# A four-layer trunk on eight cores: the sample rows' last projection in a group of their own, their v computed feature by feature, and the first weight tile issued earlier

## The edit

The sample rows' v is projected with features on partitions: four groups of eight matmuls with 16 columns each into one buffer. ScalarE takes gelu and squares it, one fp32 matmul on a 128x128 matrix of ones sums both over the partitions, and VectorE finishes the sums, the mean, the root and the scaling in [128, 4, 16] tiles. The ninth block and the transposes are gone. In half 1 of the last layer the output projection of the sample rows is a group of its own of 64 matmuls with 16 columns, placed before the last tile, which now has 256 columns; VectorE adds the sample rows in two operations. The sums of squares there go to `side`, half of each tile's sums within the tile itself; the root of a tile comes after three of the next tile's additions instead of five. GpSimd scales all of the first two tiles and three of eight feature groups of the last one, which is stored in three pieces. At the start the load of `T_V` waits for the first modulation tile instead of the last parked one, and the next load, `T_A`, waits for the latter. The plan of buffers and counts, and the host's layout of v, follow suit.

```diff
@@ -59,7 +59,7 @@
 
 
 def blocks_of(h):
-    return [(b, 128, b * 128) for b in range(8)] + ([(8, NS, HALF)] if h == 1 else [])
+    return [(b, 128, b * 128) for b in range(8)]
 
 
 def batches_of(h):
...
@@ -100,7 +100,12 @@
 
 def on_gpsimd(ti, kc):
 
-    return ti == 0 or (ti == 1 and kc < KC // 2)
+    return ti < 2 or kc >= KC - 3
+
+
+def stores(h, ti):
+
+    return ((0, 2), (2, 5), (5, 8)) if (h, ti) == (1, len(TILES[1]) - 1) else ((0, 4), (4, 8))
 
 
 def share(i, n, items):
...
@@ -503,7 +516,7 @@
         self.part = self.over("part", [128, W], BF16, "vb", 6144)
         self.rstd = sb("rstd", [128, HW])
         self.v7 = self.over("v7", [128, W], F32, "rstd", 0)
-        self.vS = self.over("vS", [NS, W], F32, "rstd", 4 * W)
+        self.vS = self.over("vS", [128, 2, 4, NS], F32, "rstd", 4 * W)
         self.rings = {
             "bank": [self.es.enter_context(self.nc.psum_tensor("bk%d" % i, [128, 512], F32)) for i in range(RINGS["bank"])],
             "side": [self.es.enter_context(self.nc.psum_tensor("side", [128, 512], F32))],
...
@@ -579,6 +592,13 @@
                     for kc in range(KC):
                         ins = e.matmul(bk[0:rows, :], self.hT[:, kc, c0:c0 + rows], w[:, kc * 512:(kc + 1) * 512], start=kc == 0, stop=kc == KC - 1)
                     ins.then_inc(S["p_v"], 1)
+                if h == 1:
+                    bk = bank("p_vs", l)
+                    for m in range(4):
+                        for kc in range(KC):
+                            c = kc * 512 + m * 128
+                            ins = e.matmul(bk[:, m * NS:(m + 1) * NS], w[:, c:c + 128], self.hT[:, kc, HALF:HW], start=kc == 0, stop=kc == KC - 1)
+                    ins.then_inc(S["p_vs"], 1)
 
                 for m in range(4):
                     w = slot("m", l, h, T_A + m)
...
@@ -587,6 +607,10 @@
                         for c, kind in enumerate(("p_ag", "p_ah", "p_ac", "p_ab")):
                             bk = bank(kind, l, h, m, ti)
                             project(bk[:, 0:n], lambda kc: w[:, (kc * 4 + c) * 128:(kc * 4 + c + 1) * 128], c0, n).then_inc(S[kind], 1)
+                    if h == 1 and m == 1:
+                        bk = bank("p_vq", l)
+                        e.wait_ge(*at("vs_sq", l))
+                        e.matmul(bk[:, 0:8 * NS], self.onesF[:, :], self.vS[:, :, :, :].rearrange("p q a b -> p (q a b)"), start=True, stop=True).then_inc(S["p_vq"], 1)
                     if m == 1 and "A" in places:
                         ada(*places["A"])
 
...
@@ -598,14 +622,6 @@
                             ins = e.matmul(bk[hh * 64:(hh + 1) * 64, m * 128:(m + 1) * 128], self.ones[:, 0:64], self.wsT[:, 2 * m + hh, :],
                                            start=True, stop=True, tile_position=(0, hh * 64))
                     ins.then_inc(S["p_rs"], 1)
-
-                if h == 1:
-                    bk = bank("p_vt", l, ring="side")
-                    e.wait_ge(S["ident_in"], 16)
-                    e.wait_ge(*at("v_full", l, 8))
-                    for m in range(4):
-                        ins = e.transpose(bk[:, m * NS:(m + 1) * NS], self.vS[:, m * 128:(m + 1) * 128], self.ident[:, :])
-                    ins.then_inc(S["p_vt"], 1)
 
 
                 if (l, h) == (0, 0):
...
@@ -705,16 +721,26 @@
                             if q == 0:
                                 e.wait_ge(*at("mg", l, h, KC - 1, ti, 2))
                             for j in range(4 * q, 4 * q + 4):
-                                out_group(j, ti)
+                                out_group(j, ti, tiles[ti][1])
                     continue
                 for ti in range(len(tiles)):
                     e.wait_ge(*at("mg", l, h, KC - 1, ti, 2))
+                    if ti == len(tiles) - 1:
+                        bk = bank("p_ws")
+                        for j in range(KC):
+                            w = slot("m", l, h, T_WO + j // 4)
+                            for kc in range(KC):
+                                b = j % 4 * 8 + kc
+                                ins = e.matmul(bk[:, j * NS:(j + 1) * NS], w[:, b * 128:(b + 1) * 128], self.mg[:, kc, HALF:HW], start=kc == 0, stop=kc == KC - 1)
+                        ins.then_inc(S["p_ws"], 1)
                     for j in range(KC):
                         e.wait_ge(*landed("m", l, h, T_WO + j // 4))
-                        out_group(j, ti)
-                        if ti and j < 4:
-                            mean_square(nl, 1, ti - 1, (2 * j, 2 * j + 1), "bank")
-                mean_square(nl, 1, len(tiles) - 1, range(KC), "bank")
+                        out_group(j, ti, tiles[ti][2])
+                        if j == 5:
+                            mean_square(nl, 1, ti, range(4), "side")
+                        if ti and j < 2:
+                            mean_square(nl, 1, ti - 1, (2 * j + 4, 2 * j + 5), "side")
+                mean_square(nl, 1, len(tiles) - 1, range(4, KC), "side")
 
 
 
...
@@ -769,6 +797,11 @@
                     g = tile("tmp", "v", l, h, blk)
                     e.wait_ge(*at("p_v", l, h, blk))
                     e.activation(out=g[0:rows, :], in_=got("bank", "p_v", l, h, blk)[0:rows, :], func=AF.Gelu_apprx_tanh).then_inc(S["v_ge"], 1)
+                if h == 1:
+                    e.wait_ge(*at("p_vs", l))
+                    e.activation(out=self.vS[:, 0, :, :], in_=got("bank", "p_vs", l)[:, 0:4 * NS].rearrange("p (a b) -> p a b", a=4), func=AF.Gelu_apprx_tanh).then_inc(S["vs_ge"], 1)
+                    e.wait_ge(*at("vs_ge", l))
+                    e.activation(out=self.vS[:, 1, :, :], in_=self.vS[:, 0, :, :], func=AF.Square).then_inc(S["vs_sq"], 1)
 
 
                 for m in range(4):
...
@@ -843,8 +876,7 @@
                             square(nl, 1, ti, kc)
                         for kc in range(KC):
                             if on_gpsimd(ti, kc):
-                                if kc == 0:
-                                    e.wait_ge(*at("sq", nl, 1, ti, KC - 1))
+                                e.wait_ge(*at("sq", nl, 1, ti, KC - 1))
                                 c0, n, n_p = tiles[ti]
                                 x = self.xT[:, kc, HALF + c0:HALF + c0 + n]
                                 e.activation(out=x, in_=x, func=AF.Identity, bias=0.0, scale=self.col(O_FG + kc)).then_inc(S["xg"], 1)
...
@@ -886,7 +918,7 @@
             c0, n, n_p = TILES[h][ti]
             x, y, t = self.msb[:, 0:n], self.rstd[:, c0:c0 + n], self.nwb[:, 0:n]
             if piece == 0:
-                e.wait_ge(*(at("p_ms", l, h, ti) if ring == "side" and (l, h) != (0, 0) else at("p_sq", l, h, ti, KC - 1)))
+                e.wait_ge(*(at("p_sq", l, h, ti, KC - 1) if (l, h) in ((0, 0), (nl, 1)) else at("p_ms", l, h, ti)))
                 e.tensor_scalar(out=x, in0=got(ring, "p_ms", l, h, ti)[:, 0:n], scalar1=1.0 / D, scalar2=EPS,
                                 op0=ALU.mult, op1=ALU.add).then_inc(S["ms"], 1)
                 e.wait_ge(*at("ms", l, h, ti))
...
@@ -1005,9 +1038,33 @@
                             ins = e.tensor_scalar(out=self.vb[:, blk, :], in0=g[:, :], scalar1=mv[:, i, 0:1], scalar2=y[:, i:i + 1], op0=ALU.subtract, op1=ALU.mult)
                             ins.then_inc(S["vb"], 1)
                         if h == 1 and blk >= 7:
-                            o = self.v7 if blk == 7 else self.vS
-                            e.tensor_scalar(out=o[0:rows, :], in0=g[0:rows, :], scalar1=mv[0:rows, i, 0:1], scalar2=y[0:rows, i:i + 1], op0=ALU.subtract, op1=ALU.mult)
+                            e.tensor_scalar(out=self.v7[0:rows, :], in0=g[0:rows, :], scalar1=mv[0:rows, i, 0:1], scalar2=y[0:rows, i:i + 1], op0=ALU.subtract, op1=ALU.mult)
                     e.memset(sm[0:1, 60:61], 0.0).then_inc(S["v_n"], 1)
+                def samples_v():
+
+                    tmp = self.hs[:, :, :].rearrange("p a b -> p (a b)")
+                    mean, x, y, t = tmp[:, 0:NS], tmp[:, NS:2 * NS], tmp[:, 2 * NS:3 * NS], tmp[:, 3 * NS:4 * NS]
+                    v = self.vS[:, 0, :, :]
+                    row = lambda a: a.unsqueeze(1).broadcast_to([128, 4, NS])
+                    feature = lambda off: self.colsT[:, off + l * 4:off + l * 4 + 4].unsqueeze(2).broadcast_to([128, 4, NS])
+                    e.wait_ge(*at("p_vq", l))
+                    sums = got("bank", "p_vq", l)[:, 0:8 * NS].rearrange("p (q a b) -> p q b a", q=2, a=4)
+                    e.tensor_reduce(out=tmp[:, 0:2 * NS].rearrange("p (q b) -> p q b", q=2), in_=sums, axis=AX.X, op=ALU.add).then_inc(S["vs_st"], 1)
+                    e.wait_ge(*at("vs_st", l, 8))
+                    step(e.tensor_scalar(out=tmp[:, 0:2 * NS], in0=tmp[:, 0:2 * NS], scalar1=1.0 / W, scalar2=None, op0=ALU.mult), "d_samp")
+                    step(e.tensor_tensor(out=t, in0=mean, in1=mean, op=ALU.mult), "d_samp")
+                    step(e.scalar_tensor_tensor(out=x, in0=x, scalar=EPS, in1=t, op0=ALU.add, op1=ALU.subtract), "d_samp")
```

(89 more changed lines are left out.)

14 lines of the change are left out of this document (4 added, 10 removed).

## The computation

```python
mod = silu(c) @ w_ada + b_ada                  # shift, scale, gate
h = rmsnorm(x, norm_g) * (1 + scale) + shift
a_b, a_c, a_h, a_g, b_u, b_v, b_g, c_x, c_g, m_a, m_b, m_c = split(h @ w_in)
y_a = a_b * short_conv(a_c * a_h) * silu(a_g)
u = gelu(b_u)
v = layernorm(gelu(b_v), lnv_g, lnv_b)         # over 512 features; v is an output too
y_b = spatial_gate(u, v, sgu_w, sgu_b) * silu(b_g)   # a sample row: u * (v * w00 + b0)
y_c = (pool_matmul(c_x) + pool_b) * pool_scale * silu(c_g)
merged = sigmoid(m_a) * (y_a @ wb[0]) + sigmoid(m_b) * (y_b @ wb[1]) + sigmoid(m_c) * (y_c @ wb[2])
x = x + gate * (merged @ w_out)
```

## Where the time went without the edit

| what | value |
|---|---|
| time, median of 3 runs | 2386.66 us (lowest 2386.02) |
| time of the profiled execution | 2387.11 us |
| its span, slowest core (all cores 2381.8 to 2385.5) | 2385.3 us |
| PE busy | 2315.5 us (97%) |
| DVE busy | 1638.3 us (69%) |
| ACT busy | 844.0 us (35%) |
| POOL busy | 111.8 us (5%) |
| chain that ended last, by engine | PE 94%, DMA 3%, DVE 2%, issue 1% |
| mean granted TensorE clock, by core | 0.987 to 0.996 |
| HBM over the span | 175 GB/s |

### Profiler output for the unedited kernel

The page is one execution under the profiler, slowest core; times in us unless marked ns, Lnnn a source line. Parts: engine busy times, 40 slices in busy tenths (PEclk is TensorE's granted clock), DMA queues, the critical chain, the costliest instruction groups (busy, mean ns, idle before and its releaser), DMA issues.

```text
span 2385.3 us, 43749 instructions; the slowest of 8 cores (2381.8 to 2385.5 us)
## 1 busy us (share of the span) xinstructions
PE 2315.5 (97%) x14172; PEld 1291.4 (54%) x14172; DVE 1638.3 (69%) x3303; ACT 844.0 (35%) x1576; POOL 111.8 (5%) x203
## 2 busy tenths in 40 slices
PE   2999999999999999999999999999999999999996
PEld 1444446666644445666654444566664444466664
DVE  4675676866767667776677667776676756767776
ACT  3343233433324324343233333343333432334333
POOL 0000000000000000000000000000000000000001
PEclk6999999999999999999999999999999999999998
DMA  9964465754454355565444546455444433445452
GB/s 224 177 112 73 85 124 94 105 94 81 84 101 86 71 88 95 93 104 91 79 85 85 93 81 113 74 91 99 87 85 78 76 73 74 91 83 69 90 113 81
DMA packets 54412, 225.56 MB, mean 95 GB/s; under 512 B 14960, under 2 KB 22000, under 8 KB 30896
## 3 DMA queue, kind: packets, MB, share of 16 engines
q0 software_dynamic: 26928, 192.43, 47.4%
q1 hardware_dynamic: 27264, 30.35, 4.3%
HBM read 405.14 MB, written 12.00 MB: 175 GB/s over the span
## 4 chain that ended last, share of the span: by engine, by line
PE 94%; DMA 3%; DVE 2%; issue 1%; SPq 0%; ACT 0%; DVEq 0%; ACTq 0%; POOLq 0%
PE bk L530 64%; PE bk L680 14%; PE bk L698 9%; PE bk L580 5%; DMA sb_xT<-wa 2%; PE side L544 1%; PE bk L629 1%; PE bk L643 1%; DMA sb_slot<-wm 0%; DMA sb_slot<-wa 0%; DVE sb_nwb L877 0%; DVE sb_nwb L876 0%; DVE sb_rstd L878 0%; DVE sb_xT L927 0%; DVE sb_xT L1219 0%
## 5 line engine op out<-in xcount | busy, mean ns | idle before, releaser
L530 PE MATMUL bk<-sb_hT,sb_slot 128*128 128x512 bf16 (+2 forms) x8960 | 1658.6, 338 | 1.3 <-DVE sb_tmp L882 0.7
L530 PEld LDWEIGHTS bk<-sb_hT,sb_slot 128*128 128x128 bf16 x8960 | 872.8, 98 | 687.6 <-issue 5.9
L833 ACT ACTIVATE sb_tmp<-bk 128x512 f32<-128x512 f32 (+2 forms) x480 | 247.0, 515 | 695.3 <-PE bk L530 631.9
L1168 DVE SCALAR_TENSOR_TENSOR sb_tmp<-sb_tmp,bk 128x512 f32<-128x512 f32 (+2 forms) x480 | 277.4, 583 | 298.8 <-PE bk L680 257.0
L698 PE MATMUL bk<-sb_mg,sb_slot 128*128 128x512 bf16 (+2 forms) x1280 | 226.1, 338 | 1.1 <-DVE sb_msb L890 1.1
L698 PEld LDWEIGHTS bk<-sb_mg,sb_slot 128*128 128x128 bf16 x1280 | 125.1, 98 | 99.8 <-issue 1.3
L1261 POOL DMA_DIRECT2D sb_slot<-wm x160 | 85.7, 536 | 1933.3 <-PE bk L530 1402.7
L787 ACT ACTIVATE sb_tmp<-sb_zbuf,sb_colsT 128x512 f32<-128x512 f32 (+2 forms) x80 | 58.2, 728 | 227.6 <-DVE sb_zbuf L1027 227.6
L680 PE MATMUL bk<-sb_yA,sb_slot 128*128 128x384 bf16 (+2 forms) x640 | 137.8, 338 | 0.0
L680 PE MATMUL bk<-sb_yC,sb_slot 128*128 128x384 bf16 (+2 forms) x640 | 137.8, 338 | 0.0
L680 PE MATMUL bk<-sb_yB,sb_slot 128*128 128x384 bf16 (+2 forms) x640 | 137.8, 338 | 0.0
(11 more groups left out here) (124 smaller groups left out, 1652.5 us busy)
## 6 DMA issues: line engine op xcount, KB each, us to landing
sb_slot<-wm POOLq DMA_DIRECT2D x160, 1024.0 KB, 10.1
sb_slot<-wa POOLq DMA_DIRECT2D x22, 1024.0 KB, 9.4
sb_xT<-xp SPq DMA_DIRECT2D x2, 2048.0 KB, 13.1
sb_xT<-wa SPq DMA_DIRECT2D x2, 2048.0 KB, 31.4
yp<-sb_xT SPq DMA_DIRECT2D x4, 1024.0 KB, 10.0
sb_xT<-xp SPq DMA_DIRECT2D x2, 1536.0 KB, 29.4
yp<-sb_xT SPq DMA_DIRECT2D x4, 768.0 KB, 3.5
sb_lnv<-lnv SPq DMA_DIRECT2D x8, 256.0 KB, 13.2
```

Source lines behind the costliest of these rows:

```text
L530: ins = e.matmul(bk, weights(kc), self.hT[:, kc, c0:c0 + wd], start=kc == 0, stop=kc == KC - 1)
L833: e.activation(out=gt[:, 0:n], in_=got("bank", "p_gt", *k)[:, 0:n], func=AF.Tanh, scale=0.5).then_inc(S["gt"], 1)
L1168: e.scalar_tensor_tensor(out=gt[:, 0:n], in0=gt[:, 0:n], scalar=1.0, in1=got("bank", "p_br", *k)[:, 0:n], op0=ALU.add, op1=ALU.mult).then_ ...
```

## On the chip

New time over old: 1.008, so slower.

The kernel became slower: 2406.43 us (median of 4 runs, 2404.17 to 2407.26) against 2386.0 to 2388.1 us for the kernel before; the ratio is 1.008 with a 95% interval of 1.0065 to 1.0095, some 19 us. The prediction of 2378 us, and its range up to 2384 us, were wrong.

What follows compares the result with a forecast made beforehand. TensorE was taken to bound the kernel, PE busy 97% of the span, except at the start and in the last 20 us; 4 + 2.5 + 2.5 = 9 us off 2386.7 gave 2378 us, range 2371 to 2384 us.

Steps and rivals of the forecast that it cites:

- The work of TensorE in the layers: Samples' v in each layer: fewer wide matmuls and transposes, more narrow ones and an fp32 matmul; net 1.0 us, 4 us overall.
- Seven buffers stand between it and TensorE: In the layers: VectorE's samples chain grows some 4 us a layer, but seven buffers separate it from TensorE.
- The strongest case against my forecast: Layers and start: longer chain empties buffers, costing TensorE 3 us a layer; early load gains nothing; 2390 us, no own chance.
- The start: Before the first projection: T_V issued some 11 us earlier, parked tile delayed 1 to 2 us, 2.5 us gained.
- The end: Last 20 us, paced by VectorE: scalings and small sample operations saved, about half given back; 2.5 us gained.
- the 64 narrow matmuls and the new waits for sums: At the end: the matmuls (2 us) and waits give back about half of what VectorE saves.
- Three of the eight last scalings: At the end, after the last root: VectorE loses three of eight scalings, 1.3 of 3.39 us.
- The four scalings of the tile before: At the end, between last addition and last root: VectorE loses four scalings of 384 columns, 2.42 us.

## Afterwards

### Why the prediction was wrong

The change was forecast to save 9 us, 4 in the layers, 2.5 at the start and 2.5 at the end. It cost 19 us. The main cause is VectorE's longer work for the samples' v in half 1 of every layer: with 14 of its 18 small operations left out and everything else of the change kept, the kernel took 2390 us instead of 2406.4 us. The rest of the loss is at the start (2.8 us) and at the end (4.3 to 6.3 us, by core).

**The work of TensorE in the layers: right, and larger than forecast.** I put the cheaper projection, without transposes but with an fp32 product, at 1.0 us a layer. The projection of v became 1.1 us shorter. With the transposes gone (0.4 us) and the fp32 product added (0.2 us) some 1.4 us a layer were free: the kernel with 14 of VectorE's operations left out is 5.5 us shorter in these stages than the kernel before.

**"Seven buffers stand between it and TensorE": this step failed.** The forecast put the cost of VectorE's longer chain to TensorE at nothing, because TensorE can run ahead by seven PSUM buffers. I knew that VectorE's chain would grow by some 4 us a layer (5.4 us for 18 operations, where 1.4 us had stood, not counting small operations saved elsewhere) and took the buffers as the answer. Buffers absorb a delay only if the engine behind them catches up. In branch A of half 1 VectorE, when it is behind, needs some 12.7 us for each weight tile (978.35 to 991.02 us on core 0 of the changed kernel) and TensorE 14.1 us, so it regains some 1.4 us a tile, and two tiles are left before branch C asks for its results. A busy share of 69% for the span hid this: between 936.4 and 995 us of the kernel before, VectorE was busy 40.2 of 58.6 us, but much of the rest are pauses of 0.1 to 0.9 us within dependent steps, in which, as its instructions are ordered, it takes up nothing. So each layer lost 2.9 to 5.1 us to the chain on core 0. Cutting the chain in pieces of three operations, put between the tiles, left the time at 2407.66 us and moved the wait from branch A to the first product of branch C (10.0 us in four layers). Whether the small operations would cost less inside those pauses, no run shows. The strongest case against my forecast, which I named and gave little weight, was this one: it said 3 us of stalls for each layer.

Waits had a second price, which I had left out. Behind a wait of 1.9 us TensorE's granted clock was 0.52 for 2.8 us, which cost 1.3 us in that layer; on cores 0, 2 and 6 this happened in two of four layers, on cores 4 and 7 in one, on cores 1, 3 and 5 in none.

**The start: the mechanism was right, its size was not.** The early T_V was to take DMA time from the last parked tile, push it back by 1 to 2 us and leave a gain of 2.5 us. On core 3 the parked tile landed 7.5 us later, and the first projection, which follows it by about 7 us of casts, modulation and hT (the projections' input), started 2.8 us later over all kernels measured, not 2.5 us earlier. With the loads as before and all else changed the kernel took 2403 us instead of 2406.4. Before the change the DMA engines of that core were already busy 80% and more of nearly every 2 us between 2 and 44 us, so a load put in early takes its time from the loads beside it, and those were the ones that hT waits for.

**The end: three terms failed.** First, the 64 narrow matmuls and the new waits for sums were to take back about half of what VectorE saves. The matmuls took 1.8 us, as forecast (2 us), but the waits were put at nearly nothing. The half sum inside each tile waits for the square of an addition that VectorE makes only after a root of 5.6 us; TensorE waited 3.3 and 4.4 us there and ran at half clock for 2.6 and 3.3 us behind. With the half sum moved behind the eighth projection the kernel took 2399.7 to 2402.3 us instead of 2406.4 us. Second, I credited VectorE with the operations moved to GpSimd. Three of the eight last scalings had been priced at 1.3 us of gain; the five left took 3.65 us beside GpSimd, the eight alone 3.39 us. The four scalings of the tile before (2.42 us) were worth 1.3 us on the way to the last root, which then waited for the last sum of squares. And with GpSimd on a whole tile just before it, that root grew by some 2.4 us once the sums were late (four operations of about 1 us that take 0.30 to 0.44 us alone). Third, nothing was set down for GpSimd's own end: its DRAIN ends 7.7 us after its last operation, and since it now scales part of the last tile, every kernel with the changed end waits 1.4 to 2.2 us for it after the last store has landed. So even with the sums mended the end brought nothing: the kernel before with the changed end and late sums stood at a ratio of 1.0002.

The parts add up roughly: the v part 11 us by the kernel that takes it back, the start 2.8 us, the end 4.3 to 6.3 us by the stages of the cores, together 18 to 20 us.

### What to carry to other kernels

Before work is moved onto an engine that is not the bottleneck, compare its pace with the bottleneck's in that very stage: buffers carry a backlog only until the next result is needed, and putting the work in pieces between the tiles changes nothing if the stage has too little room there. In a chain of tiny dependent operations VectorE started one every 0.28 us with 16 columns and every 0.33 us with 64, so count them rather than their elements. A load issued earlier on DMA engines that are full is paid by the loads beside it; ask which of them the chain waits for. Work given to GpSimd in the last microseconds can hold the end of the program; look for its DRAIN behind the last store.

### What was unexpected of the hardware

VectorE and GpSimd were slowed by each other. With the changed end and late sums, a root step of 272 columns on VectorE took 1.04 us while GpSimd multiplied in SBUF, and 0.44 us just behind it; GpSimd's eight operations took 8.17 us beside these steps, 7.68 us where almost none of them fell in its stretch. The additions that read a PSUM buffer kept their time (0.48 us for 256 columns with GpSimd at work and without). The Trainium skill, page "SBUF — State Buffer", section "SBUF: two separate sides", says that the two engines share a pair of ports that is locked for a whole instruction, for VectorE when it has two inputs in SBUF or runs in a mode that uses both ports. By that, the trace agrees for the steps with two SBUF inputs and for the additions from PSUM; the slow integer step of 0.91 us has one input, and whether it ran in such a mode no run here shows. The integer step of the same form just before it took 0.33 us beside GpSimd, hardly more than the 0.30 us alone.

A wait of TensorE of 1.9 us was followed by 2.8 us at 1.2 GHz on some cores and layers and not on others with the same wait (three cores showed none in four layers). What decides it no run here tells.

GpSimd's DRAIN at the end of the program ended 7.7 us after its last operation in all eight kernels and on all their cores, whether that operation was one of 384 columns (2367.7 us, DRAIN until 2375.4) or of 272 (2379.9 us, DRAIN until 2387.6). What it does in that time the traces do not show.
